# VectorE's order at the chunk joints: first bank of P2 read ahead of a low part; in the last chunk P1's four unions ahead of a weight sum

**Trace summary.** How to read it: one execution, slowest core, us unless ns; L and a number is a source line. 1 busy time by engine, 2 the same in 40 slices (tenths; PEclk the granted TensorE clock), 3 DMA queues, 4 the chain that set the end, 5 groups by cost and what they waited for, 6 DMA issues and landing times.

```text
span 781.8 us, 9921 instructions
## 1 busy us (share of the span) xinstructions
PE 766.6 (98%) x3640; PEld 641.9 (82%) x3640; DVE 529.0 (68%) x883; ACT 365.2 (47%) x609; POOL 58.4 (7%) x110
## 2 busy tenths in 40 slices
PE   7999999999999999999999999999999999999994
PEld 6888888888888888888888998888887888878883
DVE  5624667787776337875634879746895579667997
ACT  4522656665666733232325545544443344334442
POOL 2000000122223003000001200000000000000002
PEclk9999999999999999999999999999999999999998
DMA  8333232122222532416331451145003620262002
GB/s 296 101 119 103 68 95 78 57 81 65 82 71 82 190 105 61 127 56 245 105 108 54 162 203 40 54 154 196 27 6 113 257 56 1 57 239 81 0 1 108
DMA packets 91580, 80.29 MB, mean 103 GB/s; under 512 B 2832, under 2 KB 77584, under 8 KB 91536
## 3 DMA queue, kind: packets, MB, share of 16 engines
q1 hardware_dynamic: 90864, 79.70, 31.3%
q10 hardware_dynamic: 672, 0.01, 0.0%
HBM read 77.60 MB, written 2.10 MB: 102 GB/s over the span
## 4 chain that ended last, share of the span: by engine, by line
PE 91%; DVE 6%; DMA 1%; ACT 1%; issue 0%; POOL 0%; SPq 0%; DVEq 0%; POOLq 0%; ACTq 0%
PE acc L1382 27%; PE acc L1380 27%; PE acc L1381 27%; DVE w_lo L1211 2%; PE aux L1381 1%; PE aux L1382 1%; PE aux L1380 1%; DVE sum L1234 1%; PE aux L1493 1%; PE aux L1492 1%; DMA g_pre<-in_norm_mix_pre 1%; PE aux L1502 1%; PE aux L1567 1%; PE acc L1521 1%; PE acc L1518 1%; PE aux L1475 1%
## 5 line engine op out<-in xcount | busy, mean ns | idle before, releaser
L1380 PE MATMUL acc<-actB_hi,w_hi 128*128 128x512 f32 (+1 forms) x544 | 207.2, 381 | 0.8 <-DVE sum L1316 0.8
L1382 PE MATMUL acc<-actB_hi,w_lo 128*128 128x512 f32 (+1 forms) x544 | 205.3, 377 | 0.0
L1381 PE MATMUL acc<-actB_lo,w_hi 128*128 128x512 f32 (+1 forms) x544 | 205.0, 377 | 0.0
L929 DVE TENSOR_TENSOR w_lo<-w_raw,w_hi 128x1024 fp32r<-128x1024 f32 x72 | 87.7, 1222 | 83.2 <-ACT w_hi L646 82.6
L1380 PEld LDWEIGHTS acc<-actB_hi,w_hi 128*128 128x128 f32 x544 | 102.4, 188 | 19.6 <-DVE w_lo L1207 1.6
L1382 PEld LDWEIGHTS acc<-actB_hi,w_lo 128*128 128x128 f32 x544 | 102.4, 188 | 19.0
L1381 PEld LDWEIGHTS acc<-actB_lo,w_hi 128*128 128x128 f32 x544 | 102.5, 188 | 18.2
L646 ACT ACTIVATE w_hi<-w_raw 128x1024 fp32r<-128x1024 f32 x72 | 75.5, 1052 | 71.0 <-PE acc L1382 68.8
L1380 PE MATMUL acc<-w_hi,actB_hi 128*128 128x512 f32 x160 | 62.7, 392 | 1.3 <-DVE actB_lo L939 1.2
L1382 PE MATMUL acc<-w_hi,op_lo 128*128 128x512 f32 x160 | 63.5, 397 | 0.0
L1381 PE MATMUL acc<-w_lo,op_hi 128*128 128x512 f32 x160 | 63.4, 396 | 0.0
(11 more groups left out here) (192 smaller groups left out, 1294.4 us busy)
## 6 DMA issues: line engine op xcount, KB each, us to landing
w_raw<-in_w_in SPq DMA_DIRECT2D x44, 512.0 KB, 3.7
w_raw<-in_w_ff_in SPq DMA_DIRECT2D x32, 512.0 KB, 4.0
down_raw<-in_w_ff_out SPq DMA_DIRECT2D x16, 1024.0 KB, 6.7
w_raw<-in_w_b SPq DMA_DIRECT2D x8, 512.0 KB, 3.5
w_raw<-in_w_a SPq DMA_DIRECT2D x8, 512.0 KB, 3.5
w_raw<-in_w_o SPq DMA_DIRECT2D x8, 512.0 KB, 3.7
x<-in_x SPq DMA_DIRECT2D x4, 512.0 KB, 7.5
x<-in_x SPq DMA_DIRECT2D x1, 2048.0 KB, 8.6
```

Source lines behind the costliest of these rows:

```text
L929: nc.vector.tensor_tensor(w_lo[:, j], w_raw[:, j], w_hi[:, j].bitcast(F32), ALU.subtract).then_inc(lo_made, 1)
L1380: nc.tensor.matmul(o, a_hi, b_hi, start=first, stop=False)
L1381: nc.tensor.matmul(o, a_hi, b_lo, start=False, stop=False)
L1382: return nc.tensor.matmul(o, a_lo, b_hi, start=False, stop=last)
```

**Old kernel.**

| what | value |
|---|---|
| time, median of 3 runs | 785.38 us (783.57 to 785.66) |
| profiled execution, its own time | 783.59 us |
| its span | 781.8 us |
| TensorE (PE) busy | 766.6 us, 98% |
| VectorE (DVE) busy | 529.0 us, 68% |
| ScalarE (ACT) busy | 365.2 us, 47% |
| chain that ended last | PE 91%, DVE 6%, DMA 1%, ACT 1% |
| mean granted TensorE clock | 0.996 of full speed |

**Computes.**

```python
x = x + rms_norm(merged @ w_o, norm_mix_post)
hf = rms_norm(x, norm_ff_pre)
ff = jnp.square(jax.nn.relu(hf @ w_ff_in)) @ w_ff_out
return x + rms_norm(ff, norm_ff_post)
```

**Modification.** At P2 of the chunks 1 and 2, VectorE now adds P2's first bank to its sum before it makes the low part of the item four places ahead; then comes the low part, then the second bank. Before, the low part came first and both banks behind it. In the last chunk, at P1, the four unions (two banks, each into `sum2` and `sum6`) now come before the weight sum T3b; before, T3b came ahead of them. The instructions and their number stay the same, and so do the other engines' programs.

```diff
                     for made in {8: ["T2b"], 10: ["T4a"]}.get(at, []):
                         weight_sum(c, made)
-                    lo_ahead(item(c, at))
-                    for made in {8: ["T3b"], 10: ["T4b"]}.get(at, []):
-                        weight_sum(c, made)
+                    if name != "P2" or c == 0 or last:
+                        lo_ahead(item(c, at))
+                    if at == 10:
+                        weight_sum(c, "T4b")
+                    if at == 8 and not last:
+                        weight_sum(c, "T3b")
                     if 0 < c and not last and name in ROTATING:
                         dst = {"P1": sum1, "P6": sum6, "P4": sum4, "P2": sum2}[name]
                         for p in range(2):
                             bank_done(name, p)
                             nc.vector.tensor_tensor(dst[:, p], acc[:, p], dst[:, p], ALU.add).then_inc(taken, 1)
+                            if name == "P2" and p == 0:
+                                lo_ahead(item(c, at))
                     if last and name == "P1":
                         merged_so_far()
                         for p in range(2):
                             bank_done(name, p)
                             merge(sum2[:, p], acc[:, p], sum2[:, p])
                             merge(sum6[:, p], acc[:, p], sum6[:, p], signal=taken)
+                        weight_sum(c, "T3b")
```

**Forecast.** TensorE was taken to set the pace in the feed-forward part, VectorE the end of the last chunk. Two joints at 0.56 us, 1.1 us, plus 0 for the last chunk, off 785.38 us: predicted 784.2 us, range 783.0 to 785.5.

**After the run.** About level: a run takes 0.24% less time than it did.

The kernel takes 782.19 us after the change (median of 9 runs, 782.01 to 783.24) against 784.18 us before (9 runs, 783.38 to 785.82): ratio 0.9976, 95% interval 0.9968 to 0.9984. By this ratio it is 1.9 us faster (the two medians lie 1.99 us apart). The profiled execution took 782.01 us, its span is 780.3 us against 781.8. Nine runs of before fall into two groups, five from 783.38 to 784.18 and four from 785.38 to 785.82; what parts such groups is in the experiments.

The account below looks back on a forecast made before the run.

Parts of the forecast that it names:

- The joints: At chunks 1-2 and 2-3, reading P2's first bank first removes both TensorE stops, 0.56 us each; nothing waits for later work.
- The last chunk: At the end VectorE, not TensorE, sets the pace; moving T3b behind the unions counts as 0.
- The slower side: Last chunk: T3b ends 2.4 us later; late ScalarE rounding could stall VectorE, giving 786.7 us; slower by over 0.3%: chance 0.04.
- the sum: Whole kernel: two joints at 0.56 us give 1.1 us, the last chunk's half 0; all that follows moves forward.

**Why the time fell, and why the prediction was wrong.**

The main cause of the measured outcome: at the joints of chunks 1-2 and 2-3 TensorE had to wait for VectorE to read P2's first bank, and VectorE made a low part of 1.2 us first. With the bank read first, the new chunk's first matmul starts 0.24 us after P2's last, where it was 0.79. Over both joints TensorE won 1.35 us in the traces. With this half of the change alone the kernel took 0.9982 of the time before (0.9973 to 0.9991), 1.2 us less; one more subtraction of 1.14 us ahead of the reads at each joint made it 2.3 us slower, twice its length.

- **The joints: right in mechanism, a little small in size.** The prediction said that both stops go and that nothing waits for the later low part and second bank; the trace after shows just that. It put a joint at 0.56 us, the gap ahead of the first matmul less the pace. The matmuls behind the stop lag too, until the tenth: read from one joint's last matmul of P2 to the next one's, the kernel after won 0.67 us. Two joints are worth 1.35 us, not 1.1.
- **The last chunk: right, it is worth 0.** The prediction held that VectorE sets the end there and that moving T3b behind the unions takes nothing off it. That half alone gave a ratio of 1.0003 (0.9994 to 1.0012). It does take 0.34 us off TensorE, ahead of P6, but VectorE's read of P2's first bank came not earlier by it, and one more VectorE subtraction there cost its full 1.13 us. The Trainium skill, PSUM — Partial Sum Buffer, Engine vs sequencer instructions, says that the queues of ScalarE, VectorE and GpSimdE are strict FIFO; the traces agree: in the kernel after, the last matmul into P2's first bank starts at 766.65, and the bank is read in its turn, at 770.21.
- **The slower side did not come.** It was feared that T3b, 2.4 us later, would hold up ScalarE and then VectorE. ScalarE did wait 2.66 us for T3b, and rounded it from 743.28 to 744.34; VectorE wanted the result at 747.70.
- **The step that failed: the time that the sum was taken from.** The 1.1 us were taken from 785.38 us, the median of three runs (783.57, 785.38, 785.66). That gave 784.3, put down as 784.2, range 783.0 to 785.5, and the measured 782.19 lies below the range. With the right 1.35 us it would have been 784.0 and still a miss. The same profile that carried the sum had an execution of 783.59 us, and the fastest of the three runs agreed with it; two of three had landed in an upper group. In later runs the kernel before took 783.55 us in 26 of 27 executions (median; 783.21 to 783.78) and 786.08 in one. From 783.55 the prediction's own 1.1 us give 782.4, already below the range, and 1.35 us give 782.20, the measured time within 0.01 us. That closeness is in part luck, as single executions of one kernel spread over 0.5 us.
- **What parts the two groups.** In two traced executions with times of the upper kind (the joints' half alone, 784.13 us; T3b moved alone, 785.47) the granted clock was 0.50, the 1.2 GHz level, from 12 to 18 us of the span, and everything behind it was some 2 us late; in the four other traced executions it was 1.00, 2.4 GHz, in that stretch. All executions with a listed mean clock of 0.991 or 0.992 were 1.1 to 2.5 us longer than the median of their kernel's others, which have 0.995 to 0.997. For the first nine runs of the kernel before no clock is listed, so that their four of 785.38 to 785.82 are of this kind is inferred from their place, not shown.
- **How much of 1.9 us is the change.** In TensorE's traces, from P2's last matmul at the first joint to the last one ahead of P6 in the last chunk, it is 1.35 us (138.31 before, 136.96 after). Between executions in which the clock stayed up, 783.55 and 782.19 us, in two sets of runs, it is 1.36 us. The other 0.5 us of the ratio lies in the first nine runs of the kernel before. Four of them are in the upper group, against one of nine after. Nor do the other five fit the later runs: their median is 783.95 us, 1.8 above the kernel after, and three of them (783.95, 784.16, 784.18) lie above all 26 later executions. Why that set was longer is not shown. That the change itself makes late starts rarer has no ground in the traces, since nothing before 600 us differs in order; with T3b moved alone there were three of eleven. Nor is the 0.17 us by which the kernel after was ahead at the first joint the change's: the kernel with one more subtraction ahead of the reads keeps the order of before up to there, and its last matmul of P2 starts at 604.74, where the kernel after has 604.73 and the kernel before 604.90.

**What to carry to other kernels.**

An engine that hands back a PSUM bank should read it before it makes anything that is due later; look for the stop of TensorE at the joint, and price it from the last regular matmul to one well behind the stop, less the normal pace, since the waits view's idle (0.39 us here) was well short of the loss (0.67 us). Where one in-order engine is full to the end, a reordering that only frees another engine brings nothing: find which engine's queue the closing operations stand in. And before a small sum is taken from a measured median, lay it beside the profiled execution's own time: with two levels 2 us apart, a median of three says which level won, not what the kernel costs.

**What the runs showed of the hardware.**

The clock of the first products varies from execution to execution of one kernel. TensorE warms up with 40 small matmuls and then waits for the first normalized tile. In the kernel with the joints' half of the change alone:

```profile
1.73 5.97 PE L1434 MATMUL acc<-ident 128*128 128x128 f32 x40 [1.73 <-POOL ident L558]
10.31 3.16 PE L1425 MATMUL aux<-ident,x 128*128 128x128 f32 x16 [2.61 <-DVE x L948]
```

and in the kernel before:

```profile
1.74 7.46 PE L1431 MATMUL acc<-ident 128*128 128x128 f32 x40 [1.74 <-POOL ident L558]
10.25 2.29 PE L1422 MATMUL aux<-ident,x 128*128 128x128 f32 x16 [1.05 <-DVE x L948]
```

The tile comes at the same time in both. In the first the warm-up was over sooner (it did 17 matmuls from 4 to 6 us, the second 11), TensorE sat idle 2.61 us ahead of the tile, and during the 16 matmuls on the tile the granted clock fell: 1.00 from 10 to 11 us, 0.93 from 11.0 to 11.5, 0.50 from 11.5 on. In the second it sat idle 1.05 us, and the clock stayed at 1.00. The other late-clock trace had 2.30 us of idle there, the three others 1.47 to 1.66. So the longer idle goes with the fall in six traces; that it causes it is not shown, since the moment at which the warm-up becomes fast differs with it. Whether a longer warm-up would end this was not tried. The Trainium skill, TensorE: Matmul & The Clock Gate, What's actually happening, names the two levels of 1.2 and 2.4 GHz and says that how many matmuls run at the lower one varies from run to run of one kernel, with a cost under 1% of a typical span. In size the runs agree: 1.1 to 2.5 us of 783, about 0.3% at most, in one of 27 executions of the kernel before and in seven of 47 of the changed ones. For most of them that is more than the 1.35 us of this whole change.
